# Weights, keys and values cast on their way into SBUF instead of through bf16 copies in DRAM

**Profiler page.** The page is one execution under the profiler, slowest core; times in us unless marked ns, Lnnn a source line. Parts: engine busy times, 40 slices in busy tenths (PEclk is TensorE's granted clock), DMA queues, the critical chain, the costliest instruction groups (busy, mean ns, idle before and its releaser), DMA issues.

```text
span 1092.8 us, 14689 instructions; the slowest of 8 cores (1080.1 to 1092.8 us)
## 1 busy us (share of the span) xinstructions
PE 855.6 (78%) x4812; PEld 411.1 (38%) x4812; DVE 554.1 (51%) x1074; ACT 444.6 (41%) x732; POOL 65.2 (6%) x91
## 2 busy tenths in 40 slices
PE   0398497797697751996568799988999889999866
PEld 0244243343343520453223344433444334444453
DVE  1238537737637630645773256632566325665364
ACT  2357556566446431363135333333333433332242
POOL 4101101000000100011420000000000000000000
PEclk9999698898798976998789999989999989999999
DMA  9999999999990396424556240001400013000201
GB/s 185 192 152 129 148 138 141 142 182 146 147 176 22 120 321 250 145 59 138 173 170 215 76 154 1 1 20 58 154 1 1 20 60 114 1 1 1 101 17 33
DMA packets 72025, 117.66 MB, mean 108 GB/s; under 512 B 3895, under 2 KB 49606, under 8 KB 70512
## 3 DMA queue, kind: packets, MB, share of 16 engines
q0 software_dynamic: 43104, 38.31, 27.8%
q1 hardware_dynamic: 28848, 78.43, 22.2%
HBM read 123.19 MB, written 44.95 MB: 154 GB/s over the span
## 4 chain that ended last, share of the span: by engine, by line
PE 51%; DMA 14%; DVE 13%; ACT 11%; issue 9%; SPq 1%; DVEq 1%; ACTq 0%; POOL 0%; POOLq 0%
PE ps L658 13%; PE ps L311 10%; PE ps L632 10%; PE ps L636 9%; PE ps L434 4%; DMA x_d<-sb_xr 4%; DMA sb_xn<-x_tok 3%; ACT sb_cbuf L949 3%; DVE sb_cbuf L1345 3%; DVE sb_mT L1326 2%; DMA sb_xr<-x_tok 1%; DMA sb_xm<-x_d 1%; ACT sb_hb L712 1%; DMA o_hgrn_s<-sb_S0f 1%; PE ps L305 1%
## 5 line engine op out<-in xcount | busy, mean ns | idle before, releaser
L658 PE MATMUL ps<-sb_wdn,sb_mT 128*128 128x512 bf16 x748 | 175.5, 398 | 10.5 <-DVE sb_mT L1326 10.5
L632 PE MATMUL ps<-sb_hT,sb_wup 128*128 128x512 bf16 x704 | 173.2, 391 | 6.9 <-DVE sb_hT L1026 6.8
L636 PE MATMUL ps<-sb_hT,sb_wup 128*128 128x512 bf16 x704 | 167.5, 381 | 7.7 <-DVE sb_mT L1326 6.8
L949 ACT ACTIVATE sb_cbuf<-ps,sb_prm 128x512 f32<-128x512 f32 (+1 forms) x110 | 78.3, 712 | 232.2 <-PE ps L632 186.6
L311 PE MATMUL ps<-sb_hT,sb_win 128*128 128x512 bf16 x512 | 120.0, 400 | 6.1 <-DVE sb_hT L1026 6.1
L1026 DVE TENSOR_TENSOR sb_hT<-ps,sb_prm 128x1024 bf16<-128x1024 bf16 x33 | 40.1, 1221 | 164.0 <-PE ps L305 164.0
L658 PEld LDWEIGHTS ps<-sb_wdn,sb_mT 128*128 128x128 bf16 x748 | 75.6, 102 | 105.7 <-issue 27.5
L636 PEld LDWEIGHTS ps<-sb_hT,sb_wup 128*128 128x128 bf16 x704 | 65.0, 98 | 103.0 <-issue 35.6
L632 PEld LDWEIGHTS ps<-sb_hT,sb_wup 128*128 128x128 bf16 x704 | 68.9, 100 | 90.5 <-issue 15.8
L305 PE MATMUL ps<-sb_idb,sb_hb 128*128 128x128 bf16 x288 | 27.4, 251 | 90.3 <-ACT sb_hb L726 87.9
L434 PE MATMUL ps<-sb_wout,sb_mixT 128*128 128x512 bf16 x256 | 74.1, 445 | 10.2 <-DVE sb_vtk L1116 4.9
(11 more groups left out here) (227 smaller groups left out, 953.6 us busy)
## 6 DMA issues: line engine op xcount, KB each, us to landing
up_d<-w_up POOLq DMA_DIRECT2D x22, 512.0 KB, 67.1
sb_wup<-up_d SPq DMA_DIRECT2D x11, 1024.0 KB, 18.2
sb_xn<-x_tok SPq DMA_DIRECT2D x17, 512.0 KB, 10.9
sb_xr<-x_tok SPq DMA_DIRECT2D x17, 512.0 KB, 13.9
x_d<-sb_xr SPq DMA_DIRECT2D x17, 512.0 KB, 11.7
sb_xd<-x_d SPq DMA_DIRECT2D x17, 512.0 KB, 3.8
y_tok<-sb_xd SPq DMA_DIRECT2D x17, 512.0 KB, 2.6
sb_xm<-x_d SPq DMA_DIRECT2D x12, 512.0 KB, 4.6
```

The lines of the kernel that those rows point to most:

```text
L632: ins = pe.e.matmul(pa[:, 0:T], lhsT=wup[:, r, kk, o:o + 128], rhs=h[:, kk, 0:T], start=(kk == 0), stop=(kk == 7))
L636: ins = pe.e.matmul(pb[:, 0:T], lhsT=wup[:, r, kk, 256 + o:256 + o + 128], rhs=h[:, kk, 0:T], start=(kk == 0), stop=(kk == 7))
L658: ins = pe.e.matmul(p[:, :], lhsT=mT[:, kk, s * 128:(s + 1) * 128], rhs=wdn[:, kk, c * 512:(c + 1) * 512], start=(kk == 0), stop=(kk == 21))
L949: act.e.activation(out=cbuf[j % 3][:, 0:T], in_=banks.of('a', t, j)[:, 0:T], func=AF.Identity, scale=cw(2, j), bias=cb(j)).then_inc(c_id.t ...
```

**Old kernel.**

- measured time: 1093.45 us
- profiled execution: 1093.84 us, span 1092.8 us (core 5, the slowest; the others 1080.1 to 1088.1 us)
- busy share of the span: TensorE 78%, VectorE 51%, ScalarE 41%, GpSimd 6%
- mean granted TensorE clock: 0.915 to 0.922 of full speed on every core
- DMA, casting queue (q0): 38.31 MB, its packets 27.8% of 16 engines' span
- DMA, plain queue (q1): 78.43 MB, 22.2%
- casts of w_up into DRAM: 22 of 512 KB, median 67.1 us from issue to landing
- loads of `wup`: 11 of 1024 KB, median 18.2 us

**Reference program.**

```python
kv = rmsnorm(mem_prompt, mem_norm_g) @ w_mem_kv           # prompt: 2048 tokens on each core
def trunk_layer(x, mem_k, mem_v, ...):                    # prompt, and 16 samples x 8 tokens on each core
    h = rmsnorm(x, ln1_g)
    u, q, fp, i, g, qx = jnp.split(h @ w_in, SPLITS, axis=-1)
    o_pool = pool_mixer(u, ...)                           # trailing means, 256 channels
    o_hgrn = hgrn2_mixer(q, fp, i, g, S0, ...)            # 4 heads, state 128x128
    o_x = cross_attn(qx, mem_k, mem_v)                    # samples: keys and values (16, 256, 256) from the cache
    x = x + jnp.concatenate([o_pool, o_hgrn, o_x], -1) @ w_out
    ab = rmsnorm(x, ln2_g) @ w_up                         # w_up (1024, 5632)
    a, b = ab[..., :2816], ab[..., 2816:]
    x = x + (gelu(causal_conv3(a)) * b) @ w_down          # w_down (2816, 1024)
y = rmsnorm(x, lnf_g)
```

**Modification.** The four bf16 copies in DRAM are gone. GpSimd's queue loads w_up, w_down, keys and values from their f32 tensors straight into `wup`, `wdn`, `kst` and `Vs`, with the cast on the way. The waits that SyncE had ahead of the weight loads are now in GpSimd's program, in the same order among themselves, mixed with its state, key and value loads. SyncE's queue keeps the activations and outputs.

```diff
-        def pool_cast(n):
-            if n < 11:
-                pool.e.dma_start(out=up_d[n, :, :, 0:256], in_=cols(w_up, n * 256, (n + 1) * 256)).then_inc(c_up[n // 3].tick(n, 'a'), 16)
...
+        def pool_up(r):
+            pool.e.dma_start(out=wup[:, r, :, 0:256], in_=cols(w_up, r * 256, (r + 1) * 256)).then_inc(d_up[r].tick('a'), 16)
+            pool.e.dma_start(out=wup[:, r, :, 256:512], in_=cols(w_up, 2816 + r * 256, 2816 + (r + 1) * 256)).then_inc(d_up[r].tick('b'), 16)
+        def pool_dn(i):
+            pool.e.dma_start(out=wdn[:, 2 * i:2 * i + 2, :], in_=w_dn.rearrange("(k p) n -> p k n", p=128)[:, 2 * i:2 * i + 2, :]).then_inc(d_dn[dn_batch[i]].tick(i), 16)
         def pool_keys(g):
-            pool.wait_ge(c_k(0)); pool.wait_ge(mixh_set(3, 3))
+            pool.wait_ge(mixh_set(3, 3))
             if g >= 2:
                 pool.wait_ge(ks_T(g - 2))
-            pool.e.dma_start(out=kst[g % 2][:], in_=k_d[:, 2 * g:2 * g + 2, :, :]).then_inc(d_k[g % 2].tick(g), 16)
+            pool.e.dma_start(out=kst[g % 2][:], in_=ck[2 * g:2 * g + 2].rearrange("b (m p) f -> p b m f", p=128)).then_inc(d_k[g % 2].tick(g), 16)
...
         def pool_program():
-            for t in range(3):
-                for s in range(4):
-                    pool.wait_ge(hb_set('n1', t, s))
-                    k = 4 * t + s
-                    for n in range(17 * k // 12, 17 * (k + 1) // 12):
-                        pool_cast(n)
+            pool.wait_ge(v_mm(4, 0))
+            for r in range(3):
+                pool_up(r)
             pool_s0(0)
             pool_s0(1)
             pool_keys(0)
             pool_keys(1)
+            pool_up(3)
+            pool_up(4)
             pool_values(0)
             pool_values(1)
+            pool.wait_ge(mixh_set(3, 3)); pool.wait_ge(o_mm(3, 3)); pool.wait_ge(z_mm(3, 3))
+            pool_up(5)
             pool_s0(2)
             pool_s0(3)
+            pool_up(6)
+            pool_up(7)
             for g in range(2, 8):
                 pool_keys(g)
+            pool.wait_ge(hb_set('n2', 0, 3))
+            pool_dn(7)
+            pool_dn(8)
             for g in range(2, 6):
                 pool_values(g)
+            pool.wait_ge(decay_set(4, 3))
+            pool_dn(0)
             pool_s0b(0)
             pool_s0b(1)
             pool_values(6)
             pool_values(7)
+            pool.wait_ge(d_ops(0)); pool.wait_ge(pool_mm(4, 1)); pool.wait_ge(av_mm(7)); pool.wait_ge(mixa_set(4, 1))
             for i in range(2, 16):
+                if i in (2, 4, 6):
+                    pool_up(7 + i // 2)
                 pool_s0b(i)
                 if i + 2 < 16:
                     pool_s0(i + 2)
+            pool.wait_ge(so_mm(15)); pool.wait_ge(s0_set(15))
+            pool_dn(3)
+            for i in range(12, 16):
+                pool.wait_ge(d_ohs[i % 4](i))
+            pool_dn(9)
+            pool_dn(10)
+            pool.wait_ge(mixh_set(4, 0)); pool.wait_ge(on_mm(4, 0))
+            pool_dn(1)
+            pool_dn(2)
+            pool_dn(4)
+            pool.wait_ge(out_mm(4, 0, 1))
+            pool_dn(5)
+            pool_dn(6)
...
-        def sp_up(r):
-            sp.wait_ge(c_up[r // 3](min(10, r // 3 * 3 + 2), 'b'))
-            sp.e.dma_start(out=wup[:, r, :, :], in_=up_d[r, :, :, :]).then_inc(d_up[r].tick(0), 16)
-
-        def sp_dn(i):
-            sp.wait_ge(c_dn(16))
-            sp.e.dma_start(out=wdn[:, 2 * i:2 * i + 2, :], in_=dn_d[:, 2 * i:2 * i + 2, :]).then_inc(d_dn[dn_batch[i]].tick(i), 16)
...
         def sp_program():
-            sp.wait_ge(v_mm(4, 0))
-            for r in range(5):
-                sp_up(r)
-            sp.wait_ge(mixh_set(3, 3)); sp.wait_ge(o_mm(3, 3)); sp.wait_ge(z_mm(3, 3))
-            for r in range(5, 8):
-                sp_up(r)
```

More of the change, by code:

```diff
@@ L123, in program @@
     x1_d = nc.dram_tensor("x1_d", [2176, 1024], F32, kind="Internal").ap()
[L124 to L127, removed]
     with ExitStack() as es:
@@ L232, in program @@
         d_wkv, d_wout = sig('d_wkv', 16), sig('d_wout', 16)
-        c_up = [sig('c_up%d' % i, 16) for i in range(4)]; c_dn = sig('c_dn', 16)
-        c_k, c_v = sig('c_k', 16), sig('c_v', 16)
         d_up = [sig('d_up%d' % i, 16) for i in range(11)]; d_dn = [sig('d_dn%d' % i, 16) for i in range(5)]
@@ L628, in pe_up @@
                 r, o = j // 2, (j % 2) * 128
-                pe.wait_ge(d_up[r](0))
+                pe.wait_ge(d_up[r]('b'))
                 pa = ffn_banks.take(pe, ('a', t, j), tap_set(t, j, 0))
@@ L1461, in pool_values @@
         def pool_values(g):
-            pool.wait_ge(c_v(0)); pool.wait_ge(mixh_set(3, 3))
+            pool.wait_ge(mixh_set(3, 3))
             if g >= 2:
                 pool.wait_ge(av_mm(g - 2))
-            pool.e.dma_start(out=Vs[g % 2][:], in_=v_d[:, 2 * g:2 * g + 2, :, :]).then_inc(d_vs[g % 2].tick(g), 16)
+            pool.e.dma_start(out=Vs[g % 2][:], in_=cv[2 * g:2 * g + 2].rearrange("b (m p) f -> p b m f", p=128)).then_inc(d_vs[g % 2].tick(g), 16)
         def pool_s0(i):
@@ L1637, in sp_program @@
             sp_xr(4, 0)
[L1638 to L1642, removed]
             sp.wait_ge(spo_set(1))
             sp.e.dma_start(out=o_pool_s.rearrange("(h b) r c -> (b r) h c", h=2), in_=sp_tok[:]).then_inc(d_ops.tick(0), 16)
-            sp.wait_ge(d_ops(0)); sp.wait_ge(pool_mm(4, 1)); sp.wait_ge(av_mm(7)); sp.wait_ge(mixa_set(4, 1))
-            for r in range(8, 11):
-                sp_up(r)
             for i in range(16):
@@ L1651, in sp_program @@
                 sp.e.dma_start(out=o_hgrn_s[b4:b4 + 4, h, :, :].rearrange("b d v -> d b v"), in_=S0f[i % 4][:]).then_inc(d_ohs[i % 4].tick(i), 16)
[L1652 to L1664, removed]
             for s in range(3):
```

**Effect.** Slower: a run takes 3.2% more time than it did.

The change makes the kernel slower: 1127.21 us (median of 11 runs) against 1092.18 us (median of 10 runs of the kernel before, measured beside it), a ratio of 1.0317 with a 95% interval of 1.0297 to 1.0336. The profiled execution took 1128.95 us; its slowest core, 7, has a span of 1127.9 us. Two of the 11 runs and one of the 10 fell in a slower state of the chip (1167 to 1203 us, at a lower granted clock), and the ratio leaves them out.

A forecast was written before the change was run, and what follows sets the result against it. Tensor work was taken to bound up to 375 us, then weight loads ahead of an activation store, then TensorE's in-order wait for keys; 1093.5 - 16 + 8 + 8 - 4 + 3 = 1092.5 us, predicted 1092, range 1066 to 1116.

The forecast's parts named there:

- less contention early: Up to 375 us, input projections: without 21.5 MB of casts under the tiles, an estimated 16 us saved.
- an earlier first feed-forward tile: From 375 to 443 us: eight weight loads leave the activation store's queue, so this tile can start some 18 us earlier.
- keys late behind w_up slices: Third pair's keys land near 467 us behind 9.4 MB of casts, wanted at 459: 18 us lost, 8 more.
- state tiles and w_down late after that: Three w_up slices queued with state tiles: plus 8, less 4 for stores; last w_down slices add 3 us.
- the sum: Whole kernel: 1093.5 - 16 + 8 + 8 - 4 + 3 = 1092.5 us.
- that lead: The 18 us by which the first feed-forward tile could start earlier, predicted lost to TensorE's wait for keys.
- the case in which they would run nearer the plain rate: Faster casts into SBUF: keys in time, the 18 us stay, about 1070 us; faster by over 2% had chance 0.2.
- the first term: Up to 375 us, under the first tiles: 16 us saved without 21.5 MB of casts.
- 4 us net: State tiles sharing a queue with three w_up slices: plus 8 us, less 4 for stores no longer behind weights.

**Why the prediction was wrong.**

**The cause.** The change moved the f32-to-bf16 casts of the weights from a stretch in which the DMA engines' work was hidden behind tensor work into one in which TensorE waits for what they bring. With the bf16 copies made again in the early stretch, and every load left in the changed kernel's queue and order, the kernel took 1093.3 us, the same as before (ratio 1.0001, interval 0.9973 to 1.0028), against 1127.2 us with the casts in the loads. In the loading stretch a megabyte written with a cast took 8.2 us of all 16 DMA engines, and without it 3.0 us, through the same queue. TensorE stood 36.7 us for one pair of keys at the end of that queue. The copies were read in rows of 8 KB and the casts wrote rows of 512 B, so the run took both away; by the times of single packets most of the difference is the cast: 120 ns for each KB written with it in 512 B rows, 54 ns in 512 B rows without it, 39 ns in 8 KB rows.

**The forecast was no change, 1092 us within 1066 to 1116; the kernel took 1127.2 us.** Each mechanism in it was there, with its sign: less contention early, an earlier first feed-forward tile, keys late behind w_up slices, state tiles and w_down late after that. What failed is the sizes of all terms but one, and all in the direction of slower. By the median core's times the sum was 22.8 us short at the last key, where the largest miss lies, 6.6 us more at the first w_down matmul and 8 to 9 us more at tile 1.

- *16 us were to be saved under the first tiles.* On the median core it was 6.4 us, and 10.5 us between the slowest cores of the two traces. The chain before the change ran there through transfers of 12 to 15 us, and the sum took these as removable. With the casts gone the DMA share of tile 1's stretch fell from 1.10 to 0.14 and the tile took 81 us as before, so something just as long stood beside those transfers; that these are compute chains is argued, not shown. The better evidence was in the tiles' lengths, 81 and 84 us under full DMA engines and 78 us for the last, at half the share; and the last has less to do.
- *The first feed-forward tile was to start some 18 us earlier, beside that saving.* It started 23.3 us earlier in all, 16.9 us beyond the 6.4. The activation store that had taken 28.8 us behind eight weight loads (median of the cores) took 8.8 us. This term held.
- *The keys were to cost that lead and 8 us more.* The queue ahead of them was reckoned at 83 us from its start; it took 95 us, from 374.4 us to the landing near 469.5. At the last key the median core was 14.8 us behind the kernel before, where the sum had it 8 ahead. The rate was taken from the first 82 us of the kernel before, 9.50 MB at 86.0% of the engines, which is 7.4 us of all engines for each MB; here it was 8.2. Of those 9.50 MB, 8.4 were w_in, w_kv and w_out, cast into SBUF in rows of 1 to 2 KB, and the w_up slices write rows of 512 B. At 8.2 us the 9.4 MB ahead of the keys take 77 us instead of 70; the other 5 us are other traffic. The same row also showed casts into SBUF at that price, and spoke against the case in which they would run nearer the plain rate. The 12 us and the 9.6 us by which the first term was too large make up nearly all of the miss of 22.8 us.
- *The state tiles were to cost 4 us net and w_down 3.* From the last key to the first w_down matmul 10.6 us were added, 3.8 of them at the values, which the sum had left out though they load in the same queue. From there to tile 1 each core's stretch grew from 51.1 to 61.9 us (medians). The waits for w_down were 8.8 us (median), and on the slowest core 209 matmuls kept TensorE busy for 47.1 us at a granted clock of 0.80, where 208 took 43.4 us at 0.90 in the kernel before. The sum had put 3 us for w_down without a row behind it. Five of its pieces may only be issued at 598 to 602 us, when the samples' tiles under them fall free, and the last landed 23.78 us later, as the eight last pieces share the engines with the activations for tile 1.

**How the parts add up.** With w_up alone put back to its DRAM copy the kernel took 1110.9 us, with w_up and w_down 1097.4 us, with neither 1127.2 us. So w_up's casts are worth 16 us, w_down's 13.5 us once w_up's are away, and some 3 us are the keys' and values'. The parts aren't independent: w_down alone put back gave 1127.5 us, because the down projection of tile 0 got its 11 us back and the input projections ended 9.7 us later than in the changed kernel.

**The queue's order is the lesser part, as far as one other order shows.** With only the keys moved ahead of the last three of the eight w_up slices, the kernel took 1118.6 us. This order inside the one casting queue wins 8.6 of the 35 us, and none of it is needed once the cast is out of the loads. An order with the keys ahead of all slices, or with the values moved too, was not tried.

**The clock adds a little to each wait.** In the stretch from 417 to 471 us, which holds the 36.7 us wait, the granted clock was 0.69. The 342 matmuls from the first w_up matmul to the last key ran at 1.00 in the kernel before (443 to 483 us, TensorE busy for 38.65 us) and at 0.76 in the changed one (417 to 495 us, busy for 40.78 us). So the lower clock cost 2.1 us there, and 3.6 us in the down projection of tile 0. The loss is in the first matmuls after the wait, at the lower of the two levels, 1.2 GHz: one group of eight took 3.53 us, where such a group takes 1.73 to 1.89 us at 2.4 GHz. The sum had no term for this.

**One queue or two, and the price of one transfer.** The page "DMA: Bandwidth & Descriptors" of the Trainium skill says, under "Rules for kernel authors", that spreading transfers over the issuing engines doesn't help bandwidth, as all run on the same 16 DMA engines. These runs agree: with the weights loaded without a cast through GpSimd's queue the kernel took 1093.3 us, and through SyncE's 1092.3 us. The same page of the Trainium skill, in "Anatomy of one DMA", gives 2.0 us plus bytes over 436 GB/s for one transfer of GpSimd's path, and gives no other price for one that casts. An estimate from that figure for a 512 KB piece of w_down is 3.2 us by the bytes written and 4.4 us by those read. The quickest piece on any core took 4.0 us from its bf16 copy, through the same queue, and 5.7 us with the cast. So the estimate by the written bytes is too low for a cast; other transfers ran beside it, and no run shows one alone.

**What to carry to other kernels.**

A copy in memory that looks like waste (21.5 MB cast and written to be read again) can be free, if it is made while the DMA engines' work is hidden and makes the later, exposed load cheap. Before removing one, price the exposed load by its share of the DMA engines for each MB, and at its own row length, not by total traffic: here HBM traffic fell from 168.1 MB (123.19 read, 44.95 written) to 125.1 MB (101.69 and 23.45), and the kernel lost 35 us. The saving read from the chain of waits was too high here (16 us against 6.4), and the length of a like stretch without the load was the better estimate. In the stretch where TensorE waits in order for small loads behind large ones the costs added up, and each wait brought a lower clock with it.

**What the runs showed of the hardware that was not expected.**

- A transfer that casts takes the time of the bytes that it reads and a fixed time for each row. The traces keep a record of every packet. A packet that casts took 60, 98, 135 and 173 ns (medians, the same in every run) for rows of 512, 1024, 1536 and 2048 B written, so 37.5 ns for each 512 B written, which is 1 KB read, and 22 ns beside it. Without a cast, through the same queue in the run with all copies made again, a packet of 4 KB took 159 ns and one of 8 KB 309 ns: 37.5 ns for each KB, and 9 ns beside it.
- So a w_up slice cast on the way, in rows of 512 B, takes 120 ns of an engine for each KB written: 75 for the 2 KB read and 45 for two rows' fixed time. Its bf16 copy, in rows of 8 KB, takes 39 ns. With other packets beside them in the queue the means are higher, which gives the 8.2 and 3.0 us of all engines for each MB, 2.7 times as much. It isn't the queue, which was the same in both.
- Short rows alone are not that dear: stores of 512 B rows without a cast took 27 ns a packet, 54 ns for each KB. No run loads weights in such rows without a cast.
- Longer rows help some. w_down's rows are 2 KB. For w_down behind tile 0 the changed kernel's queues from 589 to 626 us, and then those of the kernel before from 573 to 590 us:

```profile
q0 software_dynamic: 2176, 4.19, 74.9%
q1 hardware_dynamic: 1607, 3.39, 27.3%
```

```profile
q1 hardware_dynamic: 1418, 5.18, 87.5%
```

  74.9% of 37 us for 4.19 MB is 6.6 us for each MB, and 87.5% of 17 us for 5.18 MB is 2.9 us (w_down and activations together), 2.3 times as much.
